# Gate and up of a transformer layer as seven products of tile pairs instead of eight

## Chip, core and metric

The kernel runs on 1 core of one Trainium2 chip. The metric is device time in microseconds (us) of one execution; a lower time is better. Engines are named as in the profile: PE is TensorE (PEld its weight loads), DVE is VectorE, ACT is ScalarE, POOL is GpSimd, SP is SyncE.

## What is computed

One layer of a hybrid model for 1024 rows of a prompt and 32 rows of samples (8 sequences of 4), in float32: a recurrent branch and three kinds of attention, then `post_mixer`, which is the part that matters here:

```python
merged = jnp.concatenate([rmsnorm(o_r, lp['gn_rnn']), rmsnorm(attn..., lp['gn_attn'])], axis=-1)
x = x + mods[2] * (merged @ lp['w_out'])
h = rmsnorm(x, lp['ln2']) * (1.0 + mods[4]) + mods[3]
ff = (jax.nn.silu(h @ lp['w_gate']) * (h @ lp['w_up'])) @ lp['w_down']
return x + mods[5] * ff
```

A last `rmsnorm` follows. The model width is 1024 (8 chunks of 128), the hidden width 2816 (22 tiles of 128), the rows are 1056. `w_gate` and `w_up` are 1024 x 2816, `w_down` 2816 x 1024, `w_out` 1024 x 1024.

## The kernel before

All of this stands in `trunk` (from line 2441), the last stage of the program. Rows lie along the free dimension, features on the partitions. The 1056 rows go in three groups of 352 (`GR`).

Each float32 product is made as three products of a reduced float32 type. ACT copies a tile into the reduced type (`split_hi`, line 628), DVE subtracts that from the tile to get the rest (`split_lo`, line 632), and PE multiplies hi x hi, hi x lo and lo x hi into one PSUM bank (`three_passes`, lines 636 to 638). Every matmul has its own weight load.

PE's work in order: the output projection (`out`, 12 blocks of 2 output tiles: 3 row groups x 4), and then for each of the three row groups 22 hidden tiles (`up`, each 2 x 8 x 3 matmuls, gate and then up), followed by 8 output tiles of down (`down`, each in two halves of 11 hidden tiles). So all weights of gate, up and down are loaded from DRAM and split three times. Weight blocks come through two raw buffers (SP loads them) and two pairs of split buffers; a block is split while the block before it is multiplied. After each hidden tile ACT makes the Silu of the gate from PSUM, DVE multiplies it by the up half, and both split the result into `hid_hi` and `hid_lo`, which stay in SBUF for the 22 tiles of the group.

The norm of the rows of a group is prepared during the stage before: POOL sums the squares, PE spreads the sum with a product with ones (`sum_mid`), ACT takes the root (`root_mid`), DVE the reciprocal (`rate_mid`), POOL scales and shifts (`scale_rows`). Each engine works through its own list in a fixed written order, and semaphores order the engines. `keep_clock` (line 215) puts dummy matmuls where PE would wait. At the end PE turns the rows of each group for the output, and POOL issues the stores of y for the first two groups, SP those of the last.

Of the kernel before, what the change touches and what calls it, by code (L numbers as in the profile page):

```python
# [29 lines left out]
ds = bass.ds  # L30
# [2391 lines left out]

OUT_BLOCKS = KD // 2
UP = KF
HALVES = 2
HB = KF // HALVES
FF_BLOCKS = UP + KD * HALVES
LEAD = NG * OUT_BLOCKS
YT = 3

# [21 lines left out]
def trunk(k, attnT, rate_rows, s_base, h_base, first_base, first_raw, loaded0, sample_out, out_stored, out_back, streams_flat, h_flat, attn, z_gate, xT, mods, vec, ident, ones, eps,  # L2452
# [9 lines left out]
    (loaded1, hi_done, lo_done, used, out_half, gate_summed, silu_done, mixed, hid_hi_done, hid_lo_done) = k.sems(  # L2462
        " ".join("s9_" + n for n in ("loaded1 hi_done lo_done used out_half gate_summed silu_done mixed hid_hi_done "
                                     "hid_lo_done").split()))
    (attn_squared, attn_rooted, gain_loaded, attn_scaled, rates_spread, rows_scaled, z_hi_done, z_lo_done, attn_turned, m_hi_done, m_lo_done, x_mid, x_out,
     mid_acc, n3_summed, n3_rooted, n3_rated, h_scaled, h_ready, h_hi_done, h_lo_done, pad_clear, out_acc,
     last_squared, last_acc, x_gained, n4_summed, n4_rooted, n4_rated, y_turned, y_taken_a, y_taken_v, y_stored0, y_stored1, tail_stored,
     stepped, act_stepped, pool_stepped) = k.sems(" ".join("s10_" + n for n in (
         "attn_squared attn_rooted gain_loaded attn_scaled rates_spread rows_scaled z_hi_done z_lo_done attn_turned m_hi_done m_lo_done x_mid x_out "
         "mid_acc n3_summed n3_rooted n3_rated h_scaled h_ready h_hi_done h_lo_done pad_clear out_acc "  # L2470
         "last_squared last_acc x_gained n4_summed n4_rooted n4_rated y_turned y_taken_a y_taken_v y_stored0 y_stored1 tail_stored "
         "stepped act_stepped pool_stepped").split()))
    loaded, y_stored = [loaded0, loaded1], [y_stored0, y_stored1]
# [7 lines left out]
    T9 = TILES + 1  # L2481

    def tile_rows(t):
        return min(P, ROWS - t * P)


    PARTS = NG + 1
    CHUNKS = list(range(KD))
# [3 lines left out]
    with ExitStack() as st:  # L2492
# [33 lines left out]
        def rows_of(g):  # L2526
            return slice(g * GR, (g + 1) * GR)
# [779 lines left out]
```

## Time and profile before

| | |
|---|---|
| median of 3 runs | 1696.5 us (1695.83 to 1697.57) |
| span of the profiled execution | 1691.0 us; its own time is not shown apart from those of the runs, the median lies 5.5 us above the span |
| busy: PE, DVE, ACT, POOL | 1616.3, 885.0, 768.2, 453.8 us |
| DMA | 221.5 MB, mean 131 GB/s |

The span is the time from the first to the last instruction of the core. Matmuls are pipelined: one matmul's own duration (some 320 ns for 352 columns) is longer than the distance of two starts, so what PE can do is read from counts in a stretch. Idle time of an engine that is not the bottleneck costs nothing. The rows themselves stand in the section on rows below.

### The profile page before, as it was taken

The numbers are of one execution on the slowest core, as the hardware profiler recorded it, in microseconds if no ns is written. First come the engines' busy times: TensorE is split into PE (matmuls) and PEld (weight loads), VectorE is DVE, ScalarE is ACT, GpSimd is POOL, SyncE is SP. The second block draws the span as 40 slices with busy tenths as digits, with TensorE's granted clock in tenths as the row PEclk, the third lists the DMA queues.
The fourth block names the chain that finished last, engine by engine and source line by source line (L and its number), as shares of the span: only waits on it lengthen the run. The fifth ranks groups of instructions, "written<-read, shape, count | busy, mean of one in ns | idle before, by whom it ended". The sixth has DMA issues, their size and how long they took to land.

```text
span 1691.0 us, 30160 instructions
## 1 busy us (share of the span) xinstructions
PE 1616.3 (96%) x11430; PEld 1495.4 (88%) x11430; DVE 885.0 (52%) x1471; ACT 768.2 (45%) x1227; POOL 453.8 (27%) x553
## 2 busy tenths in 40 slices
PE   6898999999799999989999999999999999999997
PEld 5687888888687888856899999999999999999997
DVE  3566576674665565356675444434454434444433
ACT  5446155434476677432344554323354323354321
POOL 4222000143354455511653040033050033000032
PEclk9999999999799999999999999999999999999999
DMA  9851655235310001065544545345545445446442
GB/s 337 311 173 35 185 160 152 67 81 146 127 63 1 2 2 58 12 263 216 158 125 127 146 129 144 109 138 151 149 124 150 122 139 159 134 126 172 120 134 90
DMA packets 303167, 221.52 MB, mean 131 GB/s; under 512 B 21189, under 2 KB 289525, under 8 KB 298902
## 3 DMA queue, kind: packets, MB, share of 16 engines
q1 hardware_dynamic: 295412, 179.30, 36.8%
q0 software_dynamic: 7104, 40.76, 6.4%
q8 instruction: 67, 1.10, 0.3%
q14 instruction: 38, 0.31, 0.1%
q10 hardware_dynamic: 546, 0.05, 0.0%
HBM read 212.53 MB, written 11.68 MB: 133 GB/s over the span
## 4 chain that ended last, share of the span: by engine, by line
PE 49%; DVE 1%; ACT 1%; issue 0%; DVEq 0%; ACTq 0%; PEldq 0%
PE banks L636 16%; PE banks L638 16%; PE banks L637 16%; DVE ff_lo L632 1%; ACT ff_hi L628 0%; DVE hT L2880 0%; PE banks L2614 0%; ACT ff_h_hi L628 0%; ACT L628 0%; PE banks L2699 0%; DVE streams L2941 0%; PE banks L215 0%; DVE spare_rows L632 0%; ACT merged_hi L628 0%; PE banks L2605 0%
## 5 line engine op out<-in xcount | busy, mean ns | idle before, releaser
L632 DVE TENSOR_TENSOR ff_lo<-ff_raw,ff_hi 128x2048 fp32r<-128x2048 f32 (+1 forms) x126 | 265.2, 2105 | 203.2 <-ACT ff_hi L628 203.1
L637 PE MATMUL banks<-low_rows,ff_hi 128*128 128x352 f32 x1120 | 359.0, 321 | 0.0
L636 PE MATMUL banks<-ff_h_hi,ff_hi 128*128 128x352 f32 x1056 | 341.6, 323 | 1.2 <-DVE ff_lo L632 1.2
L638 PE MATMUL banks<-ff_h_hi,ff_lo 128*128 128x352 f32 x1056 | 338.7, 321 | 0.0
L628 ACT ACTIVATE ff_hi<-ff_raw 128x2048 fp32r<-128x2048 f32 (+1 forms) x126 | 215.2, 1708 | 227.1 <-PE banks L638 217.6
L637 PEld LDWEIGHTS banks<-low_rows,ff_hi 128*128 128x128 f32 x1120 | 210.7, 188 | 0.3
L636 PEld LDWEIGHTS banks<-ff_h_hi,ff_hi 128*128 128x128 f32 x1056 | 198.0, 188 | 2.2 <-issue 2.0
L638 PEld LDWEIGHTS banks<-ff_h_hi,ff_lo 128*128 128x128 f32 x1056 | 198.1, 188 | 0.0
L636 PE MATMUL banks<-hid_hi,ff_hi 128*128 128x352 f32 x528 | 171.2, 324 | 2.6 <-DVE hid_lo L632 2.3
L638 PE MATMUL banks<-hid_hi,ff_lo 128*128 128x352 f32 x528 | 169.4, 321 | 0.0
L637 PE MATMUL banks<-hid_lo,ff_hi 128*128 128x352 f32 x528 | 169.2, 321 | 0.0
L628 ACT ACTIVATE hid_hi<-streams 128x352 f32 (+1 forms) x66 | 32.9, 498 | 233.9 <-DVE streams L2941 233.9
L1936 DVE TENSOR_REDUCE neg_max<-banks 128x1 f32<-128x640 f32 (+7 forms) x128 | 90.2, 706 | 89.5 <-PE banks L1751 88.0
L2941 DVE TENSOR_TENSOR streams<-streams,banks 128x352 f32<-128x352 f32 x66 | 34.4, 521 | 139.0 <-PE banks L638 138.9
L636 PE MATMUL banks<-h_hi,s_hi 128*128 128x352 f32 x288 | 101.7, 353 | 2.0 <-DVE h_lo L632 1.5
L636 PEld LDWEIGHTS banks<-hid_hi,ff_hi 128*128 128x128 f32 x528 | 99.0, 188 | 3.5 <-issue 1.9
L637 PEld LDWEIGHTS banks<-hid_lo,ff_hi 128*128 128x128 f32 x528 | 99.4, 188 | 0.0
L638 PEld LDWEIGHTS banks<-hid_hi,ff_lo 128*128 128x128 f32 x528 | 98.9, 187 | 0.0
L638 PE MATMUL banks<-h_hi,s_lo 128*128 128x352 f32 x288 | 93.2, 324 | 0.0
L637 PE MATMUL banks<-h_lo,s_hi 128*128 128x352 f32 x288 | 92.7, 322 | 0.0
L1746 PE MATMUL banks<-k_halves,q_doubled 128*128 128x320 f32 (+4 forms) x192 | 77.7, 405 | 1.6 <-POOL tail_r L1655 1.6
L445 PE MATMUL banks<-zt,w 128*128 128x256 f32 (+1 forms) x256 | 68.4, 390 | 8.1 <-DVE zt L499 4.3
(485 smaller groups left out, 3291.7 us busy)
## 6 DMA issues: line engine op xcount, KB each, us to landing
ff_raw<-in_w_gate SPq DMA_DIRECT2D x66, 512.0 KB, 4.0
ff_raw<-in_w_up SPq DMA_DIRECT2D x66, 512.0 KB, 5.3
ff_raw<-in_w_down SPq DMA_DIRECT2D x48, 384.0 KB, 4.0
late_ada<-in_w_ada SPq DMA_DIRECT2D x16, 1024.0 KB, 5.6
ff_raw<-in_w_down SPq DMA_DIRECT2D x48, 320.0 KB, 3.3
ff_raw<-in_w_out SPq DMA_DIRECT2D x24, 512.0 KB, 5.1
early_ada<-in_w_ada SPq DMA_DIRECT2D x4, 2048.0 KB, 26.7
s_raw<-in_w_in SPq DMA_DIRECT2D x48, 128.0 KB, 2.4
```

The costliest lines, as they stand in the source:

```text
L445: m = pe.matmul(ps[2 * g + c][:, 0:wide], lhsT=w1[n % 2][:, c, l, :], rhs=zt[s % 2][:, c, 0:wide], start=False, stop=False, skip_group_che ...
L628: return act.activation(hi, raw, ACT.Copy)
L632: return dve.tensor_tensor(lo, raw, hi.bitcast(F32), ALU.subtract)
L636: pe.matmul(out, lhsT=w_hi, rhs=x_hi, start=first, stop=False)
L637: pe.matmul(out, lhsT=w_hi, rhs=x_lo, start=False, stop=False)
L638: return pe.matmul(out, lhsT=w_lo, rhs=x_hi, start=False, stop=last)
L1746: pe.matmul(psum[:, at + a:at + b], lhsT=QD[h][:, tile], rhs=KS[h][:, br - 1, keys], start=True, stop=False, skip_group_check=True)
L1936: dve.tensor_reduce(nmax[:, n % 4:n % 4 + 1], psum[:, place[n]:place[n] + w], AX, ALU.max, negate=True).then_inc(max_ready, 1)
L2941: dve.tensor_tensor(silu[p], silu[p], ps[2 * (1 - p) + 1][:, 0:GR], ALU.mult).then_inc(mixed, 1)
```

## The change

- **Gate and up by seven products.** Two hidden tiles (a pair) and the two halves of the inner dimension (4 chunks of 128 each) make a 2 x 2 block matrix of weights; the two halves of the inner dimension and two quarters of the rows (264 rows each, `RQ`) make a 2 x 2 block matrix of rows. Their product is made of 7 products instead of 8, with 4 sums of weight blocks (`sum_pair`, on DVE) and 4 of row blocks (`combine`: T1 to T4, made once for each half of the rows and kept). 20 of the 22 hidden tiles go that way, in 10 steps of a gate half and an up half; each product is made for both halves of the rows (`r` in `half`) into two banks next to each other. Products 3 to 6 add onto what stands in their banks; DVE adds the results together out of PSUM (`taken`), ACT copies the first one (`first_copied`).
- **Weights once.** The rows of all four quarters are held, split, so that a weight block of gate and up is loaded once for all rows. The seven weight forms of a half go through a ring of four split buffers (`ring_hi`, `ring_lo`).
- **Two tiles stay plain** (`plain`): before the loop for the first half of the rows, after it for the second.
- **The result goes to DRAM.** After each step SP stores the product of Silu and up (`ups`) to `hid_scratch`; before down it is read back by pairs of hidden tiles and row groups of 352, and split (`hid`). One block of row forms is kept in DRAM too (`kept_scratch`).
- **Output projection** by blocks of weights and two quarters of rows: 8 weight blocks instead of 12, 768 matmuls of 264 columns.
- **Norm** in two halves of 528 rows; scaling goes from POOL to DVE, the shift to ACT, the last two of eight chunks of squares to ACT.
- **Down**: for two row groups, weight blocks for two output tiles (8, 8 and 6 hidden tiles each), then for the last group by single tiles as before. All of it is written out without loops. The stores of y go from POOL to SP. The dummy matmuls between up and down of the first group are gone; those ahead of the output projection stay.

```diff
--- before
+++ after
...
+RQ = ROWS // 4
+RP = 2 * RQ
+KH = KD // 2
+UNIT = KH * RQ * 4
+PLAIN = 2 * OUT_BLOCKS
+STEPS_W = KF // 2 - 1
+FORMS = 7
+RING = 4
+DOWN = PLAIN + 4
+PAIRS = KF // 2
+GROUP_BLOCKS = 12
+LAST_DOWN = DOWN + 2 * GROUP_BLOCKS
+HB = KF // 2
+HID_SLOTS = 12
+HID_RAWS = 3
...
+    PRODUCTS = [("B11", 0), ("T2", 2), ("T1", 4), ("T3", 2), ("B22", 4), ("B21", 0), ("T4", 2)]
...
+    def form_raw(n, idx):
+        if idx in (0, 5, 6):
+            return pair_view(n, *{0: (0, 0), 5: (0, 1), 6: (1, 1)}[idx])
+        return sums[1 if idx in (1, 4) else 0][:, :, :]
...
+            def step(i, s):
+                for j in range(2):
+                    sp.wait_ge(w_lo_done, i * (4 * FORMS) + (2 * s + j + 1) * FORMS)
+                    load_pair(j, j, ds(i * (4 * P) + (s + 2) * 2 * P, 2 * P))
+                sp.wait_ge(mixed, i * 6 + 3 + 3 * (s + 1))
+                sp.dma_start(hid_view[:, ds(i * 4 + 2 * (s + 1), 2), :], ups[:, :, :, :].rearrange("p t r j n -> p t (r j n)")).then_inc(hid_stored, 16)
...
+            def half(i, h, first):
+                f0 = h * FORMS
+                for idx, (name, bank) in enumerate(PRODUCTS):
+                    pe.wait_ge(w_lo_done, i * (4 * FORMS) + f0 + idx + 1)
+                    if first:
+                        pe.wait_ge(form_lo_done, X_NUMBER[1][name])
+                    if idx == 0:
+                        if h % 2 == 0:
+                            pe.wait_ge(mixed, i * 6 + 3 + 3 * (h // 2) - 2)
+                        else:
+                            pe.wait_ge(silu_done, i * 6 + 3 * (h // 2) + 1)
+                    elif idx == 1:
+                        pe.wait_ge(taken, i * 20 + 5 + 5 * h)
+                    elif idx in (3, 4, 6):
+                        pe.wait_ge(taken, i * 20 + 5 + 5 * h + {3: 1, 4: 2, 6: 3}[idx])
+                    elif idx == 5:
+                        pe.wait_ge(first_copied, i * 4 + h + 1)
+                    again = idx in (3, 4, 5, 6)
+                    slot = (h * FORMS + idx) % RING
+                    for r in range(2):
+                        for c in range(KH):
+                            out = ps[bank + r][:, 0:RQ]
+                            hi, lo = x_hi[r][name][:, c, :], x_lo[r][name][:, c, :]
+                            pe.matmul(out, lhsT=ring_hi[slot][:, c, :], rhs=hi, start=(c == 0 and not again), stop=False, skip_group_check=True)
+                            pe.matmul(out, lhsT=ring_hi[slot][:, c, :], rhs=lo, start=False, stop=False, skip_group_check=True)
+                            m = pe.matmul(out, lhsT=ring_lo[slot][:, c, :], rhs=hi, start=False, stop=(c == KH - 1), skip_group_check=True)
+                    m.then_inc(multiplied, 1)
...
+            for u in range(9, 2 * PLAIN):
+                out(u)
+            plain(0)
+            sum_mid(1)
+            for v in range(1, 4):
+                plain(v)
+            pe.wait_ge(plain_mixed, 3)
+            for h in range(4):
+                half(0, h, h == 0)
+            with pe.Fori(1, STEPS_W // 2) as i:
+                for h in range(4):
+                    half(i, h, False)
+            for v in range(4, 8):
+                plain(v)
+            for g in range(2):
+                for m in range(4):
+                    for kb in range(3):
+                        down_pair(g, m, kb)
...
+            def pair_form(i, h, idx):
+                hh, x = h + idx // FORMS, idx % FORMS
+                f = hh * FORMS + x
+                if x == 0:
+                    act.wait_ge(pair_loaded[hh % 2], i * 64 + hh // 2 * 32 + 32)
+                elif x in (1, 2, 3, 4):
+                    act.wait_ge(sums_made, i * 16 + hh * 4 + {2: 1, 1: 2, 3: 3, 4: 4}[x])
+                if f >= RING or not isinstance(i, int):
+                    act.wait_ge(multiplied, i * (4 * FORMS) + f - RING + 1)
+                split_hi(act, ring_hi[f % RING][:, :, :], form_raw(hh, x)).then_inc(w_hi_done, 1)
+            def half(i, h, more):
+                up = h % 2
+                dst = ups if up else gates
+                done = (i * (4 * FORMS)) + h * FORMS
+                act.wait_ge(multiplied, done + 1)
+                if up:
+                    act.wait_ge(hid_stored, i * 32 + h // 2 * 16 + 16)
+                else:
+                    act.wait_ge(mixed, i * 6 + 3 + 3 * (h // 2))
+                act.activation(dst[:, 1, :, 0, :], both(0), ACT.Copy).then_inc(first_copied, 1)
+                for idx in (4, 5, 6):
+                    pair_form(i, h, idx)
+                if more:
+                    pair_form(i, h, 7)
+                    pair_form(i, h, 8)
+                if not up:
+                    act.wait_ge(multiplied, done + 6)
+                    act.activation(gates[:, 0, :, 0, :], both(0), ACT.Silu).then_inc(silu_done, 1)
+                    act.wait_ge(taken, i * 20 + 5 + 5 * h + 4)
+                    act.activation(gates[:, 0, :, 1, :], gates[:, 0, :, 1, :], ACT.Silu).then_inc(silu_done, 1)
+                if more:
+                    pair_form(i, h, 9)
+                if not up:
+                    act.wait_ge(taken, i * 20 + 5 + 5 * h + 5)
+                    act.activation(gates[:, 1, :, :, :], gates[:, 1, :, :, :], ACT.Silu).then_inc(silu_done, 1)
+                if more:
+                    pair_form(i, h, 10)
...
+            split_form(0, "T4")
+            plain_gate(0)
+            root_mid(1)
+            shift_rows(1, 1, "B11")
+            shift_rows(1, 2, "B12")
+            plain_gate(1)
+            shift_rows(1, 3, "B22")
+            split_form(1, "B11")
+            shift_rows(1, 4, "B21")
+            plain_gate(2)
+            act.wait_ge(summed, 4 * PLAIN + 6)
+            split_form(1, "T2")
+            for idx in range(3):
+                pair_form(0, 0, idx)
+            split_form(1, "T1")
+            plain_gate(3)
+            split_form(1, "T3")
+            pair_form(0, 0, 3)
+            split_form(1, "B22")
+            act.wait_ge(form_lo_done, X_NUMBER[1]["T3"])
+            split_form(1, "B21")
+            act.wait_ge(form_lo_done, X_NUMBER[1]["B21"])
+            split_form(1, "T4")
...
+            def half(i, h, more):
+                up = h % 2
+                dst = ups if up else gates
+                first, c12, c22 = dst[:, 1, :, 0, :], dst[:, 0, :, 1, :], dst[:, 1, :, 1, :]
+                done = (i * (4 * FORMS)) + h * FORMS
+                ev = i * 20 + 5 + 5 * h
+                pair_form(i, h, 4)
+                dve.wait_ge(first_copied, i * 4 + h + 1)
+                dve.wait_ge(multiplied, done + 2)
+                dve.tensor_tensor(c12, first, both(2), ALU.add).then_inc(taken, 1)
+                pair_form(i, h, 5)
+                dve.wait_ge(multiplied, done + 3)
+                dve.tensor_tensor(c22, first, both(4), ALU.add).then_inc(taken, 1)
+                if more:
+                    sum_pair(i, h, 1)
+                pair_form(i, h, 6)
+                dve.wait_ge(multiplied, done + 4)
+                dve.wait_ge(taken, ev + 2)
+                dve.tensor_tensor(c22, c22, both(2), ALU.add).then_inc(taken, 1)
+                if more:
+                    sum_pair(i, h, 2)
+                    pair_form(i, h, 7)
+                dve.wait_ge(multiplied, done + 5)
+                dve.tensor_tensor(c12, c12, both(4), ALU.add).then_inc(taken, 1)
+                if more:
+                    pair_form(i, h, 8)
+                if up:
+                    dve.wait_ge(multiplied, done + 6)
+                    dve.wait_ge(silu_done, i * 6 + 3 * (h // 2) + 1)
+                    dve.tensor_tensor(ups[:, 0, :, 0, :], gates[:, 0, :, 0, :], both(0), ALU.mult).then_inc(mixed, 1)
+                    dve.wait_ge(taken, ev + 4)
+                    dve.wait_ge(silu_done, i * 6 + 3 * (h // 2) + 2)
+                    dve.tensor_tensor(c12, c12, gates[:, 0, :, 1, :], ALU.mult).then_inc(mixed, 1)
+                if more:
+                    pair_form(i, h, 9)
+                    sum_pair(i, h, 3)
+                dve.wait_ge(multiplied, done + 7)
+                dve.tensor_tensor(first, first, both(2), ALU.add).then_inc(taken, 1)
+                if up:
+                    dve.wait_ge(taken, ev + 5)
+                    dve.wait_ge(silu_done, i * 6 + 3 * (h // 2) + 3)
+                    dve.tensor_tensor(ups[:, 1, :, :, :].rearrange("p r j n -> p (r j n)"), ups[:, 1, :, :, :].rearrange("p r j n -> p (r j n)"),
+                                      gates[:, 1, :, :, :].rearrange("p r j n -> p (r j n)"), ALU.mult).then_inc(mixed, 1)
+                if more:
+                    sum_pair(i, h, 4)
+                    pair_form(i, h, 10)
...
+            add_last(1)
+            lo(9)
+            lo_form(0, "T4")
+            dve.wait_ge(lo_done, PLAIN + 2)
+            plain_mix(0)
+            rate_mid(1)
+            dve.wait_ge(form_lo_done, 8)
+            dve.wait_ge(form_made, 4)
+            scale_rows(1, "B11")
+            scale_rows(1, "B12")
+            plain_mix(1)
+            scale_rows(1, "B22")
+            shift_tail(2, "B12")
+            shift_tail(3, "B22")
+            lo_form(1, "B11")
+            scale_rows(1, "B21")
+            plain_mix(2)
+            dve.wait_ge(h_ready, 7 * KH)
+            dve.wait_ge(h_tail, 2)
+            combine(1, "T1", "B12", "B11")
+            dve.wait_ge(form_made, 5)
+            dve.wait_ge(form_lo_done, X_NUMBER[1]["B11"])
+            combine(1, "T2", "B22", "T1")
+            sum_pair(0, -1, 1)
+            sum_pair(0, -1, 2)
+            lo_form(1, "T2")
+            pair_form(0, 0, 0)
+            pair_form(0, 0, 1)
+            pair_form(0, 0, 2)
+            lo_form(1, "T1")
+            plain_mix(3)
+            dve.wait_ge(kept_stored, 16)
+            combine(1, "T3", "B22", "B12")
+            sum_pair(0, -1, 3)
+            sum_pair(0, -1, 4)
+            lo_form(1, "T3")
+            pair_form(0, 0, 3)
+            dve.wait_ge(h_ready, 8 * KH)
+            dve.wait_ge(form_lo_done, X_NUMBER[1]["T1"])
+            combine(1, "T4", "B21", "T2")
+            dve.wait_ge(form_made, 8)
+            lo_form(1, "B22")
+            dve.wait_ge(form_lo_done, X_NUMBER[1]["B22"])
+            lo_form(1, "B21")
+            lo_form(1, "T4")
+            with dve.Fori(0, STEPS_W // 2 - 1) as i:
+                for h in range(4):
+                    half(i, h, True)
+            for h in range(3):
+                half(STEPS_W // 2 - 1, h, True)
+            half(STEPS_W // 2 - 1, 3, False)
+            plain_block(0)
+            plain_block(1)
+            dve.wait_ge(kept_hi_done, 1)
+            split_lo(dve, kept_lo[:, :, :], kept_raw[:, :, :], kept_hi[:, :, :]).then_inc(kept_lo_done, 1)
+            lo(DOWN)
...
```

## Rows read from the trace of the kernel before

**Rows 1.** The page's head and busy times: busy us (share of span) xinstructions.
```profile
span 1691.0 us, 30160 instructions
PE 1616.3 (96%) x11430; PEld 1495.4 (88%) x11430; DVE 885.0 (52%) x1471; ACT 768.2 (45%) x1227; POOL 453.8 (27%) x553
```

**Rows 2.** The chain that ended last, by line, as the page gives it.
```profile
PE banks L636 16%; PE banks L638 16%; PE banks L637 16%; DVE ff_lo L632 1%; ACT ff_hi L628 0%; DVE hT L2880 0%; PE banks L2614 0%; ACT ff_h_hi L628 0%; ACT L628 0%; PE banks L2699 0%; DVE streams L2941 0%; PE banks L215 0%; DVE spare_rows L632 0%; ACT merged_hi L628 0%; PE banks L2605 0%
```

**Rows 3.** Stretches, PE alone: from:to, length, PE busy (instructions), granted clock, DMA.
```profile
906.00:1075.00 169.00, 168.22 (x1057) 1.00 0.48 132
...
906.00:1680.00 774.00, 770.21 (x4851) 1.00 0.48 135
```

**Rows 4.** Waits of PE from 906 to 1680 us: total us, times, longest.
```profile
PE banks L636 <- DVE hid_lo L632: 2.3, 3, 1.2
PE banks L636 <- DVE ff_lo L632: 1.4, 4, 0.8
```

**Rows 5.** DMA issues of the page: count, KB each, median us to landing.
```profile
ff_raw<-in_w_gate SPq DMA_DIRECT2D x66, 512.0 KB, 4.0
ff_raw<-in_w_up SPq DMA_DIRECT2D x66, 512.0 KB, 5.3
```

**Rows 6.** Groups of the page: gate and up, two of three passes.
```profile
L636 PE MATMUL banks<-ff_h_hi,ff_hi 128*128 128x352 f32 x1056 | 341.6, 323 | 1.2 <-DVE ff_lo L632 1.2
L638 PE MATMUL banks<-ff_h_hi,ff_lo 128*128 128x352 f32 x1056 | 338.7, 321 | 0.0
```

**Rows 7.** Timeline of PE, an earlier stage, 396 columns: start, us, what.
```profile
338.41 0.34 PE L636 MATMUL banks<-nat_hi,h_hi 128*128 128x396 f32 x1
...
338.95 0.34 PE L636 MATMUL banks<-nat_hi,h_hi 128*128 128x396 f32 x1
```

**Rows 8.** Timeline of PE, attention scores: two rounds of 256, 256, 128 columns.
```profile
445.75 0.34 PE L1746 MATMUL banks<-k_halves,q_doubled 128*128 128x256 f32 x1
445.92 0.28 PE L1748 MATMUL banks<-k_halves,q_lo 128*128 128x256 f32 x1
446.04 0.22 PE L1751 MATMUL banks<-diag_r,ident_r 128*128 128x128 f32 x1
446.10 0.33 PE L1746 MATMUL banks<-k_halves,q_doubled 128*128 128x256 f32 x1
...
446.45 0.33 PE L1746 MATMUL banks<-k_halves,q_doubled 128*128 128x256 f32 x1
```

**Rows 9.** Lines 632, 2941, 2913 of DVE: ns min/median/max, first and last start.
```profile
L632 DVE TENSOR_TENSOR s_lo<-s_raw,s_hi x24: 682/692/2558, 145.1 to 320.0; 128x512 fp32r<-128x512 f32 x24
L632 DVE TENSOR_TENSOR h_lo<-h_rows_f,h_hi x5: 1245/1250/1259, 147.7 to 163.9; 128x1056 fp32r<-128x1056 f32 x5
L2941 DVE TENSOR_TENSOR streams<-streams,banks x66: 507/522/522, 913.8 to 1591.6; 128x352 f32<-128x352 f32 x66
L2913 DVE RECIPROCAL rstd<-rstd x3: 2343/2354/2355, 864.1 to 1226.1; 128x352 f32<-128x352 f32 x3
```

**Rows 10.** Lines 628, 2814, 2748 of ACT: ns min/median/max.
```profile
L628 ACT ACTIVATE s_hi<-s_raw x24: 612/623/632, 143.5 to 319.4; 128x512 fp32r<-128x512 f32 x24
L628 ACT ACTIVATE h_hi<-h_rows_f x8: 1085/1088/1096, 146.5 to 162.8; 128x1056 fp32r<-128x1056 f32 x8
L2814 ACT ACTIVATE h_rows<-h_rows,mods,n_gain x8: 666/668/682, 880.8 to 884.8; 128x352 f32<-128x352 f32 x8
L2748 ACT ACT_TABLE_LOAD  x1: 1283/1283/1283, 968.3 to 968.3; - x1
```

**Rows 11.** Timeline of PE between up and down of the first group.
```profile
1075.40 1.95 PE L215 MATMUL banks<-ident_m 128*128 128x128 f32 x16
```

**Rows 12.** Stretches around a fall of the granted clock, PE alone.
```profile
445.00:452.00 7.00, 3.74 (x27) 0.96 0.04 5
452.00:465.00 13.00, 9.15 (x42) 0.50 0.32 122
465.00:470.00 5.00, 4.84 (x38) 0.99 0.49 210
```

More of the change, by code:

```diff
@@ new lines, in _ @@
+            with sp.Fori(0, STEPS_W // 2 - 1) as i:
+                for s in range(2):
+                    step(i, s)
+            step(0, STEPS_W - 2)
+            for t in range(2):
+                sp.wait_ge(w_lo_done, (2 * STEPS_W - 1 + t) * FORMS)
+                load_up(t, PLAIN + 2 + t)
+            sp.wait_ge(multiplied, 2 * STEPS_W * FORMS - 1)
+            sp.dma_start(kept_raw[:, :, :].rearrange("p c n -> p (c n)"), d["kept_scratch"]).then_inc(kept_loaded, 16)
+            sp.wait_ge(mixed, 3 + 3 * STEPS_W)
@@ new lines, in _ @@
+            for u in range(5):
+                out(u)
+            turn_tail()
+            for u in range(5, 9):
+                out(u)
+            sum_mid(0)
+            for u in range(9, 2 * PLAIN):
+                out(u)
+            plain(0)
[8 more added lines that the diff above has]
+                    half(i, h, False)
@@ L2744, in root_mid, with z_part @@
[L2744 to L2751 removed]
+            def z_part(q):
+                for c in range(KR) if q == 0 else (slice(0, KR),):
+                    split_hi(act, m_hi[q][:, c, :], z_gate[:, c, quarter(q)]).then_inc(z_hi_done, 1)
@@ L2847, in _ @@
[L2847 to L2854 removed]
+            hi(3)
+            part(4)
+            hi(4)
+            square_last(0)
@@ L3025, in _ @@
-            g, c = NG - 1, KD - 1
-            for i in range(KD // 2):
-                for n in range(2 * HALVES):
-                    down(i, g, n, i == KD // 2 - 1)
-            dve.wait_ge(x_out, NG * KD + 2)
+            lo(4)
+            take(6)
+            take(7)
+            add_last(0)
+            lo(5)
+            take(8)
+            rate_mid(0)
+            scale_rows(0, "B12")
+            scale_rows(0, "B22")
+            take(9)
+            scale_rows(0, "B11")
+            scale_rows(0, "B21")
@@ new lines, in _ @@
+            dve.wait_ge(h_ready, 8 * KH)
[7 more added lines that the diff above has]
+            with dve.Fori(0, STEPS_W // 2 - 1) as i:
+                for h in range(4):
+                    half(i, h, True)
+            for h in range(3):
+                half(STEPS_W // 2 - 1, h, True)
@@ new lines, in _ @@
+            half(STEPS_W // 2 - 1, 3, False)
+            plain_block(0)
+            plain_block(1)
+            dve.wait_ge(kept_hi_done, 1)
+            split_lo(dve, kept_lo[:, :, :], kept_raw[:, :, :], kept_hi[:, :, :]).then_inc(kept_lo_done, 1)
+            lo(DOWN)
+            plain_mix(4)
+            hid(0)
+            hid(1)
+            plain_mix(5)
+            hid(2)
+            lo(DOWN + 1)
+            plain_mix(6)
+            plain_mix(7)
+            for p in range(3, PAIRS):
+                hid(p)
@@ L3086, in _ @@
[L3086 to L3104 removed]
+            for q in range(4):
+                z_part(q)
```

1108 lines of the change are left out of this document (656 added, 452 removed).

## The prediction

> **What bounds the kernel now.** Read the page's busy shares first: TensorE (PE) is busy 96% of a span of 1691.0 us, VectorE (DVE) 52% [rows 1]. The chain that ended last names three lines of one helper, the three split passes of every product [rows 2]. Then the stretches: the stage that the change rewrites runs from about 906 to 1680 us, and PE is busy in 770 of those 774 us [rows 3]. So there time falls only if PE has fewer columns to stream, and any new wait of PE is paid in full. What PE waits for in that part is small: its two causes, splits that DVE had not finished, make 3.7 us [rows 4]. Weight loads by DMA land 4.0 to 5.3 us after issue [rows 5] and no wait of PE on them is of any size; that each weight is loaded once therefore gives no time by itself. Two of the half-megabyte loads go with each half of a step (20 us of PE work, below), and are issued some 15 us ahead of their use; if that cover failed, each half would lose at most those 5 us.
>
> **Gate and up, in columns.** Before: 1056 products of each pass [rows 6], three passes, so 3168 matmuls of 352 columns. In the first group 169.0 us hold 1057 matmuls [rows 3], 0.160 us each with all small waits; 3168 make 507 us. After: two of the 22 hidden tiles stay plain, 8 quarter blocks of 48 matmuls = 384; the other 20 form 10 steps of a gate half and an up half, each with 7 products x 2 row pairs x 4 chunks x 3 passes = 168, so 3360. Together 3744 matmuls of 264 columns, 0.886 of the columns before.
>
> Does a matmul cost its columns? At 396 columns three steps take 0.54 us, 0.180 each [rows 7]; 352 cost 0.160, so 0.455 ns a column at both sizes, and 264 give 0.120. The other side of a matmul is its weight load, one for every matmul [rows 1]. Two rounds of 256, 256 and 128 columns take 0.70 us, 0.117 us for each matmul, though by columns a round needs 0.29 and not 0.35 us [rows 8]: there the loads set the pace. 0.120 is 3 ns above that. I take 0.120: 3744 x 0.120 = 449 us, **a gain of 57.6 us**. Bounds: 0.117 (438 us, 11 us better), and 0.125 if columns and loads, now nearly equal, wait for each other by turns (19 us worse).
>
> The Trainium skill (TensorE: Matmul & The Clock Gate, section "Wait — 56ns, not 53.3ns?") has start to start at N / 2.4 GHz plus about 2.5 ns, 149 ns at 352 columns and 112.5 at 264. The trace doesn't agree: 160 and 180 ns at 352 and 396. By that rule for the new blocks alone they would make 421 us, 28 us less than by the rows.
>
> The output projection keeps its columns (768 x 264 for 576 x 352); down keeps its 1584 matmuls of 352. I give the first 1.5 us for DVE: norm, splits and combinations of the first half of the rows fill its queue between the additions that free PE's banks.
>
> **The steady loop.** A product is 24 matmuls, 2.88 us; a half 20.2 us. DVE rows: 512 columns 0.69, 1056 1.25, 352 out of PSUM 0.52 us [rows 9], so 528 about 0.71. A half has 7 splits and 4 sums of 512 (7.7 us), 5 additions from PSUM (3.5 us), in the up half also three multiplications (2.7 us): 11.2 or 13.9 us of 20.2. ScalarE (ACT) has less (512 in 0.62, 1056 in 1.09 [rows 10]). A ring of four weight forms leaves three products, 8.6 us, for a split pair of some 1.4 us. The tightest place is banks 2 and 3: the last product of a half must be added out of them before the second of the next half, 2.88 us later. In the up half DVE has two multiplications, a split and a sum queued ahead (2.8 us), which begin one product earlier; in the gate half it waits for ACT's Silu and split. Done in order, the addition ends 0.8 to 1.3 us after the half, a margin of 1.6 to 2.1 us. So I cost the loop at nothing. Its store waits on SyncE for the last multiplication; behind it stand only the loads of the next step, whose buffers come free later anyway.
>
> **The change-over into the loop** is not covered. The sum of squares of the second half of the rows comes after the first plain block; three plain blocks follow, 3 x 48 x 0.120 = 17.3 us. From that sum on, DVE and ACT go in turns, in us: table load and roots 1.8 [rows 10]; two reciprocals of 264 (352 took 2.35 [rows 9]) to 5.5; two scalings of 1056 to 8.0. Then a multiplication of a plain block stands in DVE's queue, and waits for ACT: eight shifts of 264 (352 took 0.67 [rows 10]; I take 0.59), table load, Silu: 13.6. Next scaling and tails 16.0; ACT's four shifts and a split 18.3; split and scaling on DVE 20.8; shifts, Silu and multiplication 24.1; two combinations 26.6; two weight sums 28.0; split of T2 and of the first weight form 29.9. PE had done at 17.3: **12.6 us idle**. Then 15 more operations on DVE (7 of 1056, 7 of 512 or 528, a small one, and a wait of 1.1 for ACT's split of T4) make 15.2 us before the first addition out of banks 2 and 3, at 45.1; PE wants them after three products, at 38.5: **6.6 us idle**. Sum 19.2 us; 10 if ACT and DVE overlap better, 28 if each step is a fifth longer.
>
> **Out of the loop**: after the last product DVE has an addition (0.7), a multiplication of 1056 (1.25) and two splits of 1024 (1.25 each) before a plain block may start: 4.5 us. The hidden rows come back through three buffers; at the start of down the third weight block is late by about 1 us. In the last group one tile passes all 22 rows in 22 x 3 x 0.159 = 10.5 us, where the groups before took 21 for two tiles; the last pairs are split only after the pass before has ended: 4 us (0 to 7). The stores of y move from GpSimd to SyncE, where weight loads two blocks ahead stand behind them: nothing.
>
> **Taken away**: 16 dummy matmuls, 2.0 us [rows 11], and some 2 of the 3.7 us of waits [rows 4].
>
> **Clock.** After 7 us in which PE was busy 3.7, the granted clock stood at 0.50 (1.2 GHz) for 13 us, and was back at 0.99 after it [rows 12]. After the idle 12.6 us I expect half rate, too; but the next three products may take until 45.1 anyway, and at half rate end at 29.9 + 17.3 = 47.2: 2 us. If 13 us at half rate followed the second idle as well, 6.5 more. The Trainium skill (TensorE: Matmul & The Clock Gate, section "HAM oscillation — how this bites in real kernels") says that waits of PE between bursts put its clock back to half, which speaks against this change; the trace agrees with it at that place.
>
> **Sum**, against the profiled execution's span of 1691.0 us and 5.5 us around it, which make the median of 1696.5: -57.6 - 2.0 - 2.0 + 1.5 + 19.2 + 4.5 + 5.0 + 2.0 = -29.4, **1667 us**.
>
> **Rivals.**
> - *Loads and columns hinder each other* (0.125 us a matmul): 1667 + 19 = 1686. For it: only 3 ns between the two. Against: nothing of the kind at 352.
> - *Matmuls at the load's pace* (0.117): 1656. For it: the rounds of rows 8; against: 352 and 396 cost their columns. By the rule of the Trainium skill (TensorE: Matmul & The Clock Gate, section "Wait — 56ns, not 53.3ns?") it would be 28 us less than the forecast; the trace bears it out at neither width.
> - *A short change-over*: ACT and DVE overlap and clock and last group cost nothing: -9 - 2 - 4 = 1652.
> - *Slower*: the loop is not bound by PE. DVE hands over banks 2 and 3 too late in each of the 20 halves, since the waits between ACT and DVE in a queue of some 16 to 19 operations cost more than I gave them. Up to 1.6 us of delay nothing happens; each further us costs 20. At 29.4 / 20 = 1.5 us beyond the margin, 3.1 in all, the gain is gone; at 4.1, 1717. For it: one queue in fixed order, and each engine waits for the other in it. Against: DVE is busy 55 to 69% of a half, GpSimd has nothing to do in the loop, and in the stage before, waits of the same kind between ACT and DVE cost PE 3.7 us in all [rows 4].
> - *Half rate through the change-over* (6.5 us more): 1674, within the forecast.
>
> **How the numbers follow.** Forecast, with stalls between 18 and 46 us: 0.56; hindrance 0.13; load's pace 0.06; short change-over 0.12; slower 0.08; two of the bad bounds together, which end near no change or a little beyond, 0.05. About 0.2% (3.4 us) is what a measurement of this kernel can tell from no change. Faster: 0.56 + 0.13 + 0.06 + 0.12 = 0.87; of the last 0.05 four go to same, one to slower with the 0.08: 0.04 and 0.09. The range takes in the rivals up to hindrance and, below, the load's pace with a short change-over in part: 1645 to 1690.
>
> **What would show it.** Right: matmuls of 264 columns 0.120 us apart; PE busy over 97% in stretches of the loop; two gaps, about 12 and 7 us, between the third plain block and the fourth product, ended by DVE; one of 4 to 5 us after the loop; a loop of 20 halves in about 404 us; loads of weights of gate and up a third as many bytes. Wrong: a gap of PE in every half ahead of its second product, ended by DVE's addition out of PSUM (the slower rival), or a pitch of 0.125 us without gaps (hindrance). What makes the prediction wrong most easily is the change-over, where two engines' queues add some 30 estimated steps.

## The result, and the profile after

The changed kernel takes 1681.75 us (median of 4 runs, 1678.29 to 1684.65) against 1697.03 for the kernel before (4 runs, 1695.83 to 1701.46): ratio 0.9913, 95% interval 0.9889 to 0.9938, that is 10.5 to 18.8 us. It is faster by about 15 us, where the forecast was 29.4. The profiled execution took 1680.59 us with a span of 1678.8, 1.8 us apart, as in all later runs of both kernels. So the 5.5 us that the forecast put between span and median are no fixed cost: the traced execution of the kernel before, with its span of 1691.0 us, must have been a faster one than the median, at about 1692.8 us (an estimate from that distance). The two traced spans differ by 12.2 us, less than the medians and within the interval. One execution of a kernel below (two buffers), 1739.51 us at a granted clock of 0.897, belongs to a slower state and is left out of its figures.

PE's time can be cut into shares without rest, from the start of its first matmul of the output projection to its last matmul: each matmul counts from its own start to the next start, so a gap belongs to the matmul before it (worked out from all starts in the two traces). Sums and transposes that lie within the output projection are counted with it.

| us of PE | before | after | difference | forecast |
|---|---|---|---|---|
| output projection | 96.89 | 100.27 | +3.4 | +1.5 |
| gate and up | 507.21 | 480.20 | -27.0 | -33.9 |
| down | 253.77 | 268.86 | **+15.1** | **+5.0** |
| other sums, transposes, dummy matmuls | 16.29 | 13.40 | -2.9 | -2.0 |
| sum | 874.16 | 862.72 | -11.4 | -29.4 |

The page's head, busy times and the chain by line, as in [rows 1, 2]:

```profile
span 1678.8 us, 30981 instructions
...
PE 1579.8 (94%) x12183; PEld 1458.5 (87%) x12184; DVE 960.5 (57%) x1680; ACT 706.3 (42%) x1243; POOL 391.5 (23%) x479
...
PE banks L2830 8%; PE banks L2829 8%; PE banks L2831 8%; PE banks L636 5%; PE banks L637 5%; PE banks L638 5%; DMA hid_raw<-hid_scratch 2%; DVE ff_lo L632 1%; ACT rows_B L3014 1%; ACT ff_hi L628 1%; DVE rows_T L3325 1%; DVE hid_lo L632 1%; DVE xT L3271 0%; DVE x_lo_T L632 0%; ACT hid_hi L628 0%
```

In the chain before no DMA stood. Now the reads of the hidden rows do, with 2% of the span. The stretches of PE, as in [rows 3] (from:to, length, busy, clock, DMA): the whole loop with the change-over's second gap and the gap behind it, a stretch within it, and down.

```profile
944.90:1365.60 420.70, 413.48 (x3360) 0.99 0.23 80
1000.00:1100.00 100.00, 100.00 (x824) 1.00 0.22 75
...
1391.10:1667.70 276.60, 266.74 (x1663) 0.99 0.51 163
```

The loop has no hole once it runs: 824 matmuls in 100 us, PE busy all the time. Down has 10 us of holes, where before it had 0.2. The waits of PE from 906 to 1680 us name the places (us, times, longest), as in [rows 4]:

```profile
PE banks L636 <- DVE ff_lo L632: 11.0, 5, 3.7
PE banks L2829 <- DVE ring_lo L632: 10.3, 1, 10.3
PE banks L636 <- DVE plain_lo L632: 4.4, 1, 4.4
PE banks L2829 <- DVE gate_rows L3379: 2.9, 1, 2.9
```

The second and fourth are the change-over (ahead of the first and of the fourth product), the third is the way out of the loop. Of the first, 9.8 us are down's: gaps at 1406, 1478, 1491 and 1577 us, each at a point where down begins with new hidden rows or still takes them in. The DMA issues of the page, as in [rows 5]:

```profile
ff_raw<-in_w_down SPq DMA_DIRECT2D x32, 512.0 KB, 4.5
...
hid_raw<-hid_scratch SPq DMA_DIRECT2D x33, 352.0 KB, 5.4
```

Why a read of hidden rows makes PE wait for a split of *weights* is seen in the queues ahead of the gap at 1478 us, ACT first, then SP (start, us; in brackets the idle time before and what ended it):

```profile
1465.08 1.49 ACT L628 ACTIVATE ff_hi<-ff_raw 128x1536 fp32r<-128x1536 f32 x1 [5.77 <-PE banks L638]
1469.24 0.79 ACT L628 ACTIVATE hid_hi<-hid_raw 128x704 fp32r<-128x704 f32 x1 [2.67 <-DMA hid_raw<-hid_scratch]
1470.25 1.71 ACT L628 ACTIVATE hid_hi<-hid_raw 128x704 fp32r<-128x704 f32 x2 [0.21 <-DMA hid_raw<-hid_scratch]
1474.17 0.79 ACT L628 ACTIVATE hid_hi<-hid_raw 128x704 fp32r<-128x704 f32 x1 [2.21 <-DMA hid_raw<-hid_scratch]
1477.00 0.79 ACT L628 ACTIVATE hid_hi<-hid_raw 128x704 fp32r<-128x704 f32 x1 [2.03 <-DMA hid_raw<-hid_scratch]
1477.69 1.90 ACT L628 ACTIVATE ff_hi<-ff_raw 128x2048 fp32r<-128x2048 f32 x1
...
1462.94 9.42 SPq L2651 DMA_DIRECT2D hid_raw<-hid_scratch  x5
1472.41 1.02 SPq L2642 DMA_DIRECT2D ff_raw<-in_w_down  x2
```

Five pairs of hidden rows stand in ACT's queue ahead of the next weight block. SP may issue the read of a pair only when DVE has split the pair three before it, so five reads take 9.4 us to issue, and ACT is idle for most of that. The weight block, which needs no wait of its own, is reached at 1477.69; DVE subtracts until 1481.9; PE had started the last matmul before the gap at 1478.1.

### The profile page after: what moved, and what is told of

Read it like the earlier page. It is cut to its first block, busy times and chain, and to the rows that moved or that the text cites. A ratio compares the mean times of both kernels' runs of the same rounds, so it can differ in the third digit from the quotient of the medians.

```text
span 1678.8 us, 30981 instructions
## 1 busy us (share of the span) xinstructions
PE 1579.8 (94%) x12183; PEld 1458.5 (87%) x12184; DVE 960.5 (57%) x1680; ACT 706.3 (42%) x1243; POOL 391.5 (23%) x479
## 4 chain that ended last, share of the span: by engine, by line
PE 40%; DVE 6%; ACT 3%; DMA 2%; issue 1%; SPq 0%; DVEq 0%; ACTq 0%
PE banks L2830 8%; PE banks L2829 8%; PE banks L2831 8%; PE banks L636 5%; PE banks L637 5%; PE banks L638 5%; DMA hid_raw<-hid_scratch 2%; DVE ff_lo L632 1%; ACT rows_B L3014 1%; ACT ff_hi L628 1%; DVE rows_T L3325 1%; DVE hid_lo L632 1%; DVE xT L3271 0%; DVE x_lo_T L632 0%; ACT hid_hi L628 0%
## 5 line engine op out<-in xcount | busy, mean ns | idle before, releaser
L2829 PE MATMUL banks<-x_hi_T,ring_hi 128*128 128x264 f32 x640 | 182.3, 285 | 2.9 <-DVE gate_rows L3379 2.9
L2830 PE MATMUL banks<-x_lo_T,ring_hi 128*128 128x264 f32 x640 | 182.7, 285 | 0.0
L2831 PE MATMUL banks<-x_hi_T,ring_lo 128*128 128x264 f32 x640 | 182.4, 285 | 0.0
L632 DVE TENSOR_TENSOR ff_lo<-ff_raw,ff_hi 128x2048 fp32r<-128x2048 f32 (+2 forms) x50 | 107.6, 2152 | 113.6 <-ACT ff_hi L628 113.6
L2829 PE MATMUL banks<-x_hi_B,ring_hi 128*128 128x264 f32 x480 | 137.5, 286 | 10.3 <-DVE ring_lo L632 10.3
L2830 PE MATMUL banks<-x_lo_B,ring_hi 128*128 128x264 f32 x480 | 137.7, 287 | 0.0
L2831 PE MATMUL banks<-x_hi_B,ring_lo 128*128 128x264 f32 x480 | 137.4, 286 | 0.0
L2829 PEld LDWEIGHTS banks<-x_hi_T,ring_hi 128*128 128x128 f32 x640 | 121.1, 189 | 3.1 <-DVE ring_lo L632 3.1
L2831 PEld LDWEIGHTS banks<-x_hi_T,ring_lo 128*128 128x128 f32 x640 | 120.9, 189 | 0.0
L2830 PEld LDWEIGHTS banks<-x_lo_T,ring_hi 128*128 128x128 f32 x640 | 120.8, 189 | 0.0
L636 PEld LDWEIGHTS banks<-hid_hi,ff_hi 128*128 128x128 f32 x528 | 100.3, 190 | 11.3 <-DVE ff_lo L632 11.3
L2829 PEld LDWEIGHTS banks<-x_hi_B,ring_hi 128*128 128x128 f32 x480 | 91.6, 191 | 10.5 <-issue 10.5
```

The source lines that it names most:

```text
L632: return dve.tensor_tensor(lo, raw, hi.bitcast(F32), ALU.subtract)
L636: pe.matmul(out, lhsT=w_hi, rhs=x_hi, start=first, stop=False)
L2829: pe.matmul(out, lhsT=ring_hi[slot][:, c, :], rhs=hi, start=(c == 0 and not again), stop=False, skip_group_check=True)
L2830: pe.matmul(out, lhsT=ring_hi[slot][:, c, :], rhs=lo, start=False, stop=False, skip_group_check=True)
L2831: m = pe.matmul(out, lhsT=ring_lo[slot][:, c, :], rhs=hi, start=False, stop=(c == KH - 1), skip_group_check=True)
```

## The experiments

**Buffers for the hidden rows.** The new ones have a semaphore each and lie on SBUF that is free by then (the fifth read of the first group waits for that). Shown is the size alone.

```diff
-HID_RAWS = 3
+HID_RAWS = 6
```

> One size changed: the hidden rows come back from DRAM through six raw buffers instead of three. Theory (round trip): in down a read of hidden rows is issued only after the split of the pair three before it, and lands 5.4 us (median) later; ACT waits for it, and the weight splits queued behind it come late for PE. Then the gaps of PE of 2.7, 3.9 and 4.0 us at 1406, 1478 and 1577 us go, and the stretches at half clock behind the last two go with them: 10 to 13 us less than the changed kernel, down 264 to 267 us instead of 276.7. Rival (busy time): the splits themselves, 704 columns of hidden rows and up to 2048 of weights on ACT and DVE, are too much work for the time of a weight block; then more buffers give 0 to 2 us and the gaps stay where they are.

Measured: 1669.28 us, ratio 0.9856 (0.9835 to 0.9876). PE's waits in down are gone, down as a stretch takes 262.1 us (2 less than expected), and PE's share for it is 254.31 us, 0.5 above the kernel before. Down as a stretch of PE, and the same queue of ACT:

```profile
1391.80:1653.90 262.10, 262.10 (x1663) 1.00 0.53 168
...
1463.07 1.49 ACT L628 ACTIVATE ff_hi<-ff_raw 128x1536 fp32r<-128x1536 f32 x1 [5.76 <-PE banks L638]
1466.74 0.79 ACT L628 ACTIVATE hid_hi<-hid_raw 128x704 fp32r<-128x704 f32 x1 [2.19 <-DMA hid_raw<-hid_scratch]
1467.77 0.79 ACT L628 ACTIVATE hid_hi<-hid_raw 128x704 fp32r<-128x704 f32 x1 [0.23 <-DMA hid_raw<-hid_scratch]
...
1470.72 0.79 ACT L628 ACTIVATE hid_hi<-hid_raw 128x704 fp32r<-128x704 f32 x1 [0.20 <-PE banks L638]
1471.42 1.90 ACT L628 ACTIVATE ff_hi<-ff_raw 128x2048 fp32r<-128x2048 f32 x1
```

From the end of one weight split to the start of the next ACT needs 6.9 us instead of 11.1, with the same work between. Now two buffers:

> The same size changed the other way: two raw buffers instead of three. Round trip: a pair of hidden rows then takes about (5.4 + 1.5) / 2 = 3.5 us instead of (5.4 + 1.5) / 3 = 2.3 us, while PE wants one about every 2.5 us where the reads go on beside down; PE's waits in down grow from 10.6 us to 20 to 30 us, the time by 10 to 20 us. Rival (busy time of the splits): within 2 us of the changed kernel.

Measured: 1698.13 us (median of nine), ratio 1.0029 (1.0014 to 1.0044): with two buffers the whole change is lost. Down's share of PE is 284.90 us. PE's waits from 1380 us on, and ACT's from 1391 to 1652:

```profile
PE banks L636 <- DVE ff_lo L632: 22.4, 5, 8.0
...
ACT hid_hi L628 <- DMA hid_raw<-hid_scratch: 46.5, 24, 4.3
```

With three buffers ACT's line has 33.5 us, with six 14.7. So with 2, 3 and 6 buffers down takes 284.9, 268.9 and 254.3 us of PE, with the same splits in each. The rival, busy time of the splits, falls.

**The change-over**, first by the order of one step. On ACT:

```diff
             shift_rows(1, 2, "B12")
-            plain_gate(1)
             shift_rows(1, 3, "B22")
             split_form(1, "B11")
             shift_rows(1, 4, "B21")
+            plain_gate(1)
             plain_gate(2)
```

and `plain_mix(1)` on DVE to the same place.

> One step moved in the change-over: Silu and multiplication of the second plain block stand behind the scaling, shifts and splits of the rows, just ahead of those of the third, on ACT and DVE. In the changed kernel DVE waits 4.6 us at that place for ACT's table load and Silu, and PE idles 10.6 us after the third plain block. If the order of the two queues makes that gap, it shrinks to 5 to 7 us, and the time by 3 to 6 us (the half clock behind it may be shorter too). If the length of the work between the sum of squares and the first product makes it, whatever its order, the gap stays at 10 to 11 us and the time within 1.5 us.

Measured: 1680.37 us, ratio 0.9913 (0.9892 to 0.9935), that of the changed kernel. The wait ahead of the first product became 9.2 instead of 10.3 us, and that ahead of the fourth 3.8 instead of 2.9, so the two together stayed at 13.0 instead of 13.2. Second, the weights of the first step moved into DVE's waits (ACT's splits likewise):

```diff
             scale_rows(1, "B12")
+            sum_pair(0, -1, 1)
+            sum_pair(0, -1, 2)
             plain_mix(1)
...
+            pair_form(0, 0, 0)
             lo_form(1, "B11")
             scale_rows(1, "B21")
+            pair_form(0, 0, 1)
+            pair_form(0, 0, 2)
+            sum_pair(0, -1, 3)
+            sum_pair(0, -1, 4)
             plain_mix(2)
+            pair_form(0, 0, 3)
```

> Steps moved in the change-over: the four sums of the first step's weights and the splits of its first four weight forms stand between the scalings of the rows, on ACT and DVE, in places where DVE waited 4.6, 2.0 and 2.4 us for ACT, and no longer behind the scalings. Theory (length of the work that follows the sum of squares, in one queue): DVE's queue behind the last scaling gets 5.3 us shorter (0.68 + 0.69 + 0.68 + 1.28 + 0.68 + 0.68 + 0.68); the gap of PE after the third plain block falls from 10.6 to 5 to 7 us, the first addition out of PSUM comes 3 to 5 us earlier, and the time falls by 3 to 5 us. Rival: ACT's queue sets it (its shifts come late behind the splits moved ahead of them): the gap stays over 9 us and the time within 1.5 us, as where the step of the second plain block was moved.

Measured: 1681.80 us, ratio 0.9927 (0.9911 to 0.9942). PE's waits in the change-over:

```profile
PE banks L2829 <- DVE gate_rows L3380: 6.4, 1, 6.4
PE banks L2829 <- DVE plain_rows L3336: 4.7, 1, 4.7
PE banks L2829 <- issue: 1.3, 1, 1.3
```

The first gap shrank as expected (4.7), but 6.4 now stand ahead of the fourth product: 12.4 in all, where it was 10.3 + 2.9 = 13.2. The first addition out of PSUM still comes behind all row forms, and DVE now waits three times 1.15 us for ACT's splits there, where it waited once. Neither theory holds: the gap moved, though not for the rival's reason. What counts in this run is the end of the exchange between ACT and DVE, not the first product: the fourth product starts 42.3 us after the sum of squares, where it was 44.0, and the rest of the gain at the first product was lost again.

**The way out of the loop.** DVE's first plain block inside the last half:

```diff
                 if more:
                     pair_form(i, h, 8)
+                else:
+                    plain_block(0)
```

> One step moved at the way out of the loop: DVE splits the first of the last two plain weight blocks (two subtractions of 1024 columns) inside the last half, behind the fourth addition of that half, instead of behind everything. Theory: PE's 4.6 us after the loop are this queue, an addition, a multiplication of 1056 and the splits; with the block split earlier the gap is 1 to 2.5 us, the half clock behind it goes or gets shorter, and the time falls by 3 to 6 us against the changed kernel. Rival: the moved splits delay the last three additions and multiplications of the half by 2.5 us, PE's banks come free late within the half, and the gap only changes its place: 0 to -1.5 us.

Measured: 1679.42 us, ratio 0.9918 (0.9895 to 0.9942), not to be told from the changed kernel. The gap after the loop is gone, and a new one stands 11.6 us into the plain blocks. PE's wait, and what holds ACT:

```profile
PE banks L636 <- DVE plain_last L3335: 3.6, 1, 3.6
...
1374.08 1.91 ACT L628 ACTIVATE ff_hi<-ff_raw 128x2048 fp32r<-128x2048 f32 x1 [8.73 <-DMA ff_raw<-in_w_down]
1375.89 0.37 ACT L3034 ACTIVATE silu_rows<-banks 128x264 f32<-128x264 f32 x1
```

The third plain block needs the first one's banks; their Silu stands behind a weight split for down, and that waits 8.73 us for its load, which was not moved. PE reaches the point earlier and waits there. The rival was right about the change of place, wrong about where.

**All three together.**

> Six raw buffers for the hidden rows, the plain block split inside the last half, and the weights of the first step ahead of the rows, together. The three act in different stages, so they should add: -13 (six buffers against the changed kernel) - 3 to -6 - 3 to -5, that is 1658 to 1664 us. If what one saves is lost to another wait later (the clock, or the reads of down, which begin earlier), less than two thirds of the sum arrives.

Measured: 1667.73 us, ratio 0.9841 (0.9827 to 0.9854), 3.7 us above the expected range, and within the interval of the six buffers alone. Of the three only the buffers brought time that can be measured.

**What a matmul costs.** Two sizes in the loop; down and the plain blocks are whole. The first edit is shown, the second has 232 in place of 200. Both kernels leave out columns of the result.

```diff
-out = ps[bank + r][:, 0:RQ]
-hi, lo = x_hi[r][name][:, c, :], x_lo[r][name][:, c, :]
+out = ps[bank + r][:, 0:200]
+hi, lo = x_hi[r][name][:, c, 0:200], x_lo[r][name][:, c, 0:200]
```

> Leaves out 64 of the 264 columns of each matmul of the loop, 3360 matmuls of 200 columns with the same weight loads, sums and splits: it measures what sets the distance of two matmuls, 121.8 ns at 264 columns. Columns alone: 0.455 ns x 200 = 91 ns, or 121.8 x 200 / 264 = 92 ns. Weight loads alone: about 117 ns, as in the rounds of rows 8, and the loop is hardly shorter (less than 20 us). Between 92 and 117 ns a load has a length of its own that bounds the pitch there; with waits of PE for DVE in each half the pitch can't be read from the length of the loop, only from neighbours.

> Leaves out 32 of the 264 columns of each matmul of the loop. At 200 columns the distance of two matmuls was 111.7 ns, at 264 it is 121.8. If it is the longer of the two, columns or a weight load of about 112 ns, it stays at 112 ns (232 x 0.455 = 106 ns), and the 264 columns lie above the load by themselves. If columns and loads hinder each other where they are nearly equal, it lies clearly over 112, on the line between the two, at 116 to 117 ns.

Measured: 1650.50 and 1647.73 us, one run each. Over 100 us of the loop, 200 columns first, then 232:

```profile
1000.00:1100.00 100.00, 100.00 (x898) 1.00 0.25 84
...
1000.00:1100.00 100.00, 100.00 (x897) 1.00 0.27 86
```

The distance of neighbouring starts is 111.74 and 111.75 ns, so between these two widths the columns don't count at all; the 0.117 us of [rows 8] had hinted at such a floor. At 264 columns it is 121.8 ns, at 352 in gate and up before 159.2, at 396 in the stage of [rows 7] 180.8 (means over neighbouring starts without gaps, at the full clock of 2.4 GHz). Columns over 2.4 GHz are 110.0, 146.7 and 165.0 ns, which leaves 11.8, 12.6 and 15.8: neither a line through zero nor one fixed part fits all three widths. The 264 columns lie 10 ns above the floor. Hindrance of columns and loads should show at 232 as well, whose columns come to 106 ns at 0.455 ns each, near the floor, and it doesn't. What the 1.8 ns over the forecast's 120 are made of, no run shows.

**The clock.** Dummy matmuls in the three gaps:

```diff
+            keep_clock(pe, ps[4], ident, 80)
             pe.wait_ge(plain_mixed, 3)
...
+                    if first and idx == 3:
+                        pe.wait_ge(plain_mixed, 4)
+                        keep_clock(pe, ps[6], ident, 36)
...
+            keep_clock(pe, ps[6], ident, 34)
             for v in range(4, 8):
                 plain(v)
```

> Measures what the clock takes outside down: dummy matmuls of 128 columns (0.12 us each) stand in PE's three gaps, 80 after the third plain block, 36 ahead of the fourth product, 34 after the loop, each fewer than the gap holds; DVE and ACT are untouched. In the changed kernel the granted clock is 0.50 for 13.7, 3.4 and 6.8 us behind these gaps, which costs half of each where PE is not waiting anyway. Theory (my term for the clock, 2 us, was too small): the three stretches at half clock go; the first gives nothing, since the fourth product waits for DVE until 959 us whatever the clock, the other two give 1.7 and 3.4: 4 to 6 us less than the changed kernel. Rival (half clock is absorbed by waits for DVE everywhere): within 1.5 us.

> The same dummy matmuls together with the six raw buffers for the hidden rows. If the clock's cost outside down and the wait for the hidden rows are two separate terms, they add: 1669.3 (six buffers alone) less 3 to 5, that is 1664 to 1667 us, and no gap of PE over 1 us between 965 us and the last transposes but the one after the loop. If the clock falls again later in spite of the dummies, or the dummies delay the first products, it stays at 1668 to 1671 us.

Measured: 1688.91 us (ratio 0.9975, 0.9963 to 0.9988) and, with six buffers, 1676.46 (0.9896, 0.9883 to 0.991). Both missed for one reason: a dummy takes 0.223 us, since each is two matmuls in the trace, and [rows 11] count those; the dummies outlasted the gaps. Again with 44, 21 and 19:

> The dummy matmuls of the run before, cut to the gaps: one takes 0.223 us (36 took 8.0 us), not 0.12, since each is recorded as two matmuls. Now 44 after the third plain block (9.8 us of a gap of 10.4), 21 ahead of the fourth product (4.7 of some 5.3 with the clock at full rate), 19 after the loop (4.2 of 4.5). The run before, with 33.4 us of dummies, was at 1.00 throughout and its last plain blocks took 23.4 us instead of 25.5. Theory: half clock outside down costs 3 to 5 us (1.7 behind the fourth product, 2 to 3.4 behind the loop, the first stretch nothing), so 1676 to 1679 us. Rival (absorbed everywhere): 1680 to 1682 us.

> The same short dummy matmuls with the six raw buffers for the hidden rows. If clock and hidden rows are two separate terms, 1669.3 (six buffers alone) less 3 to 5: 1664 to 1667 us, the fastest so far. If absorbed, 1668 to 1670 us.

Measured: 1679.39 us, ratio 0.9916 (0.9901 to 0.9932), and 1666.71, ratio 0.9835 (0.9822 to 0.9849). Stretches of PE in the changed kernel, and then with the short dummies:

```profile
936.70:950.30 13.60, 5.42 (x24) 0.50 0.10 40
960.60:964.00 3.40, 3.40 (x18) 0.50 0.29 83
1363.30:1370.10 6.80, 4.49 (x20) 0.50 0.86 314
```

```profile
936.00:950.00 14.00, 13.54 (x118) 1.00 0.07 27
960.00:964.00 4.00, 4.00 (x34) 1.00 0.14 16
1363.00:1370.00 7.00, 6.88 (x58) 1.00 0.98 343
```

The half clock is gone, and from the first plain block to down it takes 478.9 us instead of 482.5 (the dummies included). That is 3.5 us in the trace, as expected; by the ratios it can't be told from the changed kernel, since the intervals overlap. With six buffers the median is 2.6 us lower. 1666.71 us is the fastest seen with all columns, 13.2 us below the changed kernel if the ratios' difference, 0.0078, is taken of the time before, though its interval overlaps that of the three together.

## Why the prediction was right in sign and wrong in size

Sign and mechanism of the gain held: the loop is bound by PE and runs without a hole, and the gain comes from columns. The size missed, -11.4 us of PE's time instead of -29.4. The misses come to 18.0 us in all, and part of them cancelled: the change-over was priced 5.7 us too high, while down, clock and output projection were priced too low and the gain from columns too high. Had the change-over's price been right, the forecast would have been further off, so that the miss is not larger is luck. The steps, from the largest miss:

- **Down, "5.0": 15.1. This is the step that failed.** The prediction saw that the hidden rows come back through three buffers, and made of it a weight block 1 us late at the start and 4 us in the last group. It left out the round trip: read 5.4 us, split, only then the next read. It gave the second group nothing, where the gaps at 1478 and 1491 us stand, and gave no reason for that. In the last group its 4 us meet the gap at 1577 us, 4.0 us, by luck: the reason given was splits that come late after the pass before, and with six buffers and the same splits that gap is gone too. Six buffers bring 14.6 of the 15.1 us back, so the cause is shown. 10.5 us of the 15.1 are gaps; behind two of them the clock is at half for 3.4 us each, where 22 matmuls start 293 ns apart instead of 160, 2.9 us; the rest is a distance of 160.4 ns instead of 159.4, whose cause no run shows.
- **Columns, "a gain of 57.6" and "2.0" for old waits: 51.2.** 3744 x 0.1218 = 456.0 against 507.2; in the kernel with short dummies, where PE stays at full clock in gate and up, the same matmuls take 456.2. The term that was mis-sized is "0.455 ns a column at both sizes, and 264 give 0.120": it is 0.452 at 352, 0.457 at 396 and 0.461 at 264 columns, so 0.1218, 1.8 ns too little on 3744 matmuls, 6.7 us. The 2.0 was counted twice: the 0.160 held those waits already.
- **Change-over, "19.2": 13.5; way out, "4.5": 4.5.** The gaps are 10.45, 3.04 and 4.52 us by starts, where 12.6, 6.6 and 4.5 were said. The two queues' steps were priced well: the first product starts 29.7 us after the sum of squares (29.9 were said), the fourth 44.0 (45.1). The gaps are shorter mainly because PE came to them later. It waited 1.5 us right behind the sum, which the forecast lacks, so its third plain block ended at 19.2 instead of 17.3; and its first three products took 11.3 us instead of 8.6, as 23 of their 72 matmuls ran at half clock, 220 ns apart. The moved steps show that the price of the change-over is no single wait in it.
- **Clock, "2.0": 6.2 in gate and up** (480.2 - 456.0 - 18.0). It fell at all three gaps. What it costs is less, 3.5 us: with the clock at full rate the fourth product still starts 44.0 us after the sum of squares, so the first stretch, the only one in the sum, costs nothing, and the two that the sum left out cost the 3.5. The Trainium skill (TensorE: Matmul & The Clock Gate, section "HAM oscillation — how this bites in real kernels") has waits between bursts setting the clock back. The trace agrees at these three places, and at two of down's four gaps.
- **Output projection, "1.5": 3.4.** Gaps of PE come to 6.2 us instead of 4.0; 768 matmuls 121.1 ns apart take 0.9 us more than 576 at 160.0, where "keeps its columns" said nothing; 0.4 come from the sums within it. No run tests what makes the gaps.
- **Loads of weights at nothing, loop's queues at nothing**: both held, 100.00 us busy in 100.

Of the rivals, hindrance fell with the two widths, the load's pace is not reached at 264 columns, and the slower one needed a delay in each half, of which there is none. The short change-over came in part, but neither clock nor last group cost nothing; half clock behind the second gap lasted 3.4 us, not 13. What came was a mechanism that the forecast had priced at 1 us: work moved off one stage (hidden rows that stayed in SBUF) returned as a wait in another.

## What to carry to other kernels

Data sent to DRAM and read back through a few buffers can cost a round trip per buffer and not bandwidth: here the same bytes with the same splits took 284.9, 268.9 and 254.3 us of PE with 2, 3 and 6 buffers. Read time plus split time, divided by the number of buffers, against the rate at which the consumer wants the data is a first look, but it would have let three buffers pass: 2.3 us for a pair, where PE wants one every 2.5. Look also at what stands in that queue behind a whole batch of reads, since that is who makes PE wait: at 1478 us a weight block behind five pairs. And where two engines hand work to and fro in fixed queues, moving one step out of a gap can move the gap, as in both trials here; price the end of the exchange.

## What was not expected of the hardware

- Matmuls of 200 and 232 columns both start 111.75 ns apart, each with its own weight load. A dummy, which is a float32 matmul of 128 columns and two matmuls in the trace, takes 0.223 us, about twice that. The Trainium skill (TensorE: Matmul & The Clock Gate, section "Wait — 56ns, not 53.3ns?") has columns / 2.4 GHz plus about 2.5 ns. The trace doesn't agree for these passes with a weight load each: 11.8, 12.6 and 15.8 ns are left at 264, 352 and 396 columns.
- At half clock nothing is left over: 264 columns start 220 ns apart, 352 columns 293 ns, which is columns / 1.2 GHz. So half clock made a matmul of this loop 1.8 times as long and not twice.
- In down after the change 352 columns start 160.4 ns apart, before it 159.4 (160.2 with six buffers). No run tells why.
- A short gap can cost a second time. After 4.0 us without a new matmul at 1577 us the granted clock was 0.50 for 3.4 us; after 2.7 us at 1406 it stayed at 1.00.
